# Latent and f weight tiles taken alternately in the projection front of a hybrid attention and HGRN2 layer

### What does this kernel compute?

```python
h = rmsnorm(x, norm_mix_pre[i])                       # x (512, 1024)
z = h @ w_in[i]
cq, ckv, kr, hq, hff, hfb, hi, hg = jnp.split(z, IN_SPLITS, axis=-1)   # 256, 128, 32, 5 x 512
a = rmsnorm(mla(cq, ckv, kr, ...), att_out_norm[i])   # attention from normed latents
r = hgrn2(hq, hff, hfb, hi, hg, lbs[0, i], lbs[1, i], ...)   # f = lb + (1 - lb) * sigmoid(hf); recurrence
mix = jnp.concatenate([a, r], axis=-1) @ w_o[i]
x = x + rmsnorm(mix, norm_mix_post[i])
...                                                   # squared-ReLU MLP, per-layer embedding with a gate
```

### What does the change do?

Latent and f tiles stand alternately in the list of tiles, and each pair is used k by k: latent rows of k, f rows of k, then k + 1. The first f tile, as the first latent tile, is loaded and split in halves. x's rows (`x_all`) are loaded behind the last f tile, and ScalarE still squares them. A one-element Sigmoid stands before the last pair. The reading of the latent bank moves from in front of the f tiles into `MIDDLE`, its squares behind the use of the first g tile. The loads of `w_q` and `w_kv` move three tiles back.

```diff
-TILES = [(k, j) for k in KINDS for j in range(COUNT[k])]
+TILES = [(k, j) for j in range(KD // 2) for k in ("lat", "f")] + [(k, j) for k in KINDS[2:] for j in range(COUNT[k])]
...
+HALVED = 2
...
 MIDDLE = """
-    high.g2 low.g2 lat_turn sig.0 use.g0 kr_copy high.g3 use.g1 sig.1 low.g3 high.h0 use.g2 sig.2 low.h0 use.g3
-    lat_copy use.h0 sig.4 decay.0 proj.0 high.h1 decay.1 proj.1 proj_act.0 high.h2 low.h1 proj.2 proj_act.1 proj.3
-    high.h3 proj_dve.2 low.h2 use.h1 proj_act.2 high.q0 proj_dve.3 use.h2 low.h3 proj_act.3 high.q1 proj.4 q_rot
-    use.h3 proj_act.4 low.q0 high.q2 proj.5 proj_dve.4 sig.3 use.q0 low.q1 proj_act.5 high.q3 proj_dve.5 proj.6
...
+    high.g2 low.g2 lat_read high.g3 low.g3 use.g0 lat_sq lat_root use.g1 high.h0 low.h0 use.g2 sig.0 lat_norm
+    high.h1 use.g3 low.h1 use.h0 sig.1 high.h2 lat_turn kr_copy lat_copy low.h2 use.h1 sig.2 high.h3 proj.0
+    decay.0 proj.1 sig.4 proj_act.0 low.h3 proj_act.1 use.h2 proj.2 decay.1 high.q0 proj.3 proj_act.2 proj_dve.2
+    low.q0 use.h3 proj_act.3 proj_dve.3 high.q1 proj.4 q_rot high.q2 proj_act.4 proj.5 proj_dve.4 sig.3 use.q0
...
 def schedule():
...
-    s.append(("first_half",))
-    for k in range(KD):
-        s.append(("xs", k))
-        if k in (0, 1, 3, 5):
-            split((0, 1, 3, 5).index(k))
-    use("lat", 0, ahead=False)
-    use("lat", 1)
-    s += [("x_sq", 0), ("x_sq", 1), ("bounds",)]
-    use("lat", 2)
-    s += [("x_sq", 2), ("x_sq", 3), ("x_root",)]
-    use("lat", 3)
-    s += [("lat_read",), ("lat_root",)]
-    use("f", 0)
-    s += [("lat_norm",)]
-    use("f", 1)
-    use("f", 2)
-    n = FIRST["f"] + 3
-    s += [("use", n, None)]
+    def both(j):
+
+        for i in range(2):
+            s.extend([("use", 2 * j, (None, i)), ("use", 2 * j + 1, (None, i))])
+
+    s += [("half", 0), ("xs", 0), ("half", 1)]
+    split(0)
+    s.append(("xs", 1))
+    split(1)
+    both(0)
+    s.append(("xs", 2))
+    split(2)
+    s.append(("xs", 3))
+    split(3)
+    both(1)
+...
+    s.append(("bounds",))
+    split(6)
+    split(7)
+    both(2)
+    s += [("x_sq", 0), ("x_sq", 1)]
+    split(8)
+    s += [("x_sq", 2), ("x_sq", 3)]
+    split(9)
+    s.append(("x_root",))
+    s.append(("sig_table",))
+    both(3)
...
-            sp.dma_start(raw[0][:, 0:LAT + Q_LORA], w_stream[0, :, 0:LAT + Q_LORA]).then_inc(half_loaded, 16)
-            for k in range(KD):
+            sp.dma_start(raw[0][:, 0:LAT + Q_LORA], w_stream[0, :, 0:LAT + Q_LORA]).then_inc(half_loaded[0], 16)
+            sp.dma_start(xt[:, 0, :], x_t[0:P, :]).then_inc(x_loaded[0], 16)
+            sp.dma_start(raw[1][:, 0:BANK], w_stream[STREAM_AT["f"], :, 0:BANK]).then_inc(half_loaded[1], 16)
+            load(0)
+            for k in range(1, KD):
                 sp.dma_start(xt[:, k, :], x_t[k * P:(k + 1) * P, :]).then_inc(x_loaded[k], 16)
-                if k in (0, 1, 3, 5):
-                    load((0, 1, 3, 5).index(k))
+                load(k)
...
-            load(4)
             for t in range(CHUNKS):
                 sp.dma_start(x_all[:, t, :], x_rows[t * P:(t + 1) * P, :]).then_inc(rows_loaded[t], 16)
-                if t == 1:
-                    load(5)
-            load(6)
-            load(7)
-            for n in range(8, NT):
+            for n in range(KD, NT):
                 load(n)
-                if n == FIRST["g"] + 2:
+                if n == FIRST["h"] + 1:
                     sp.dma_start(w_q[:, :, :], w_uq.rearrange("(k p) c -> p k c", p=P)).then_inc(uq_loaded, 16)
...
+                elif kind == "sig_table":
+                    act.wait_ge(filled, 2)
+                    act.activation(one_col[:, :], minus_half[:, 0:1], ACT.Sigmoid)
...
+                elif kind == "lat_sq":
                     act.wait_ge(x_squared, CHUNKS)
                     act.wait_ge(lat_read, 1)
                     act.activation(front_junk[:, 0:Q_LORA], cq[:, :], ACT.Square, scale=float(Q_LORA) ** -0.5,
...
-                if part is None:
+                if part is None or part == (None, 1):
                     last.then_inc(used, 1)
```

More of the change, by code:

```diff
@@ L54 @@
 KINDS = ["lat", "f", "g", "h", "q", "hg", "v", "wo", "ple", "up", "down", "gate"]
-FIRST = {k: sum(COUNT[j] for j in KINDS[:n]) for n, k in enumerate(KINDS)}
-TILES = [(k, j) for k in KINDS for j in range(COUNT[k])]
+TILES = [(k, j) for j in range(KD // 2) for k in ("lat", "f")] + [(k, j) for k in KINDS[2:] for j in range(COUNT[k])]
 NT = len(TILES)
-END = {k: FIRST[k] + COUNT[k] for k in KINDS}
+FIRST = {k: TILES.index((k, 0)) for k in KINDS}
+END = {k: TILES.index((k, COUNT[k] - 1)) + 1 for k in KINDS}
+HALVED = 2
 RAW = 7
@@ L133 @@
 MIDDLE = """
-    high.g2 low.g2 lat_turn sig.0 use.g0 kr_copy high.g3 use.g1 sig.1 low.g3 high.h0 use.g2 sig.2 low.h0 use.g3
-    lat_copy use.h0 sig.4 decay.0 proj.0 high.h1 decay.1 proj.1 proj_act.0 high.h2 low.h1 proj.2 proj_act.1 proj.3
-    high.h3 proj_dve.2 low.h2 use.h1 proj_act.2 high.q0 proj_dve.3 use.h2 low.h3 proj_act.3 high.q1 proj.4 q_rot
-    use.h3 proj_act.4 low.q0 high.q2 proj.5 proj_dve.4 sig.3 use.q0 low.q1 proj_act.5 high.q3 proj_dve.5 proj.6
-    use.q1 decay.2 proj_act.6 high.hg0 proj.7 low.q2 proj.8 proj_act.7 decay.4 high.hg1 use.q2 proj_dve.8 proj.9
@@ new lines @@
+    decay.0 proj.1 sig.4 proj_act.0 low.h3 proj_act.1 use.h2 proj.2 decay.1 high.q0 proj.3 proj_act.2 proj_dve.2
+    low.q0 use.h3 proj_act.3 proj_dve.3 high.q1 proj.4 q_rot high.q2 proj_act.4 proj.5 proj_dve.4 sig.3 use.q0
+    low.q1 proj_act.5 high.q3 proj_dve.5 proj.6 use.q1 decay.2 proj_act.6 high.hg0 proj.7 low.q2 proj.8 proj_act.7
+    decay.4 high.hg1 use.q2 proj_dve.8 proj.9 high.hg2 low.q3 proj.10 proj_dve.9 use.q3 low.hg0 proj.11 q_sig
+    proj_dve.10 high.hg3 use.hg0 job.0 low.hg1 high.v0 proj_dve.11 use.hg1 q_mul low.hg2 xq.0 high.v1 job.1
@@ new lines @@
+    use.hg2 job.2 low.hg3 xq.2 high.v2 decay.3 xq.1 use.hg3 score.0 low.v0 hg_sig high.v3 score.1 value.1.0 low.v1
+    hg_mul ln.2 ln.1 value.1.1 max.0 ln.3 value.1.2 low.v2 exp.0 value.1.3 max.1 exp.1 log.2 value.1.4 low.v3
+    value.1.5 log.1 p_turn.0 value.1.6 first.0 p_copy.0 p_turn.1 value.1.7 first.1 value_read.1 mix_keys.1
+    p_copy.1 value.2.0 value.2.1 pv.0 score.2 k_sum max.2 exp.2 value.2.2 pv.1 score.3 level.0 max.3 exp.3
+    grow_keys.0 mix_keys.2 value.2.3 p_turn.2 level.1 pick.0 p_copy.2 value.2.4 p_turn.3 grow.0 p_copy.3 value.2.5
@@ new lines @@
+    log.3 pv.2 score.4 max.4 exp.4 late_loads grow_keys.1 mix_keys.3 value.2.6 pv.3 score.5 level.2 pick.1 max.5
+    exp.5 grow.1 value.2.7 job.3 value_read.2 job_exp.3 p_turn.4 p_copy.4 own_load value.3.0 p_turn.5 p_copy.5
+    kd.3 grow_keys.2 mix_keys.4 level.3 pick.2 job.4 job_exp.4 grow.2 value.3.1 pv.4 score.6 max.6 exp.6 kd.4
+    value.3.2 pv.5 score.7 max.7 exp.7 grow_keys.3 mix_keys.5 level.4 pick.3 job.5 job_exp.5 grow.3 value.3.3
+    p_turn.6 p_copy.6 kd.5 value.3.4 p_turn.7 p_copy.7 grow_keys.4 mix_keys.6 level.5 pick.4 value.3.5 grow.4 pv.6
@@ new lines @@
+    value.3.6 pv.7 grow_keys.5 mix_keys.7 level.6 pick.5 value.3.7 grow.5 att_mul att_sq att_root value_read.3
+    value.0.0 level.7 att_scale value.0.1 state.0 high.wo0 pick.6 value.0.2 state.1 low.wo0 grow.6 s_copy a_turn.0
+    value.0.3 high.wo1 s_add a_high.0 low.wo1 a_low.0 value.0.4 pick.7 value.0.5 high.wo2 low.wo2 value.0.6
+    value.0.7 high.wo3 value_read.0 use.wo0 low.wo3 o.0 o.1 high.wo4 low.wo4 o_sq.0 o_root.0 use.wo1 o_sq.1
+    o_root.1 high.wo5 o_gate.0 o_gate.1 use.wo2 o_scale.0 o_scale.1 a_turn.1 a_turn.2 low.wo5 a_high.1 a_low.1
@@ L158 @@
+    a_high.2 use.wo3 a_low.2 high.wo6 use.wo4 low.wo6 p_high high.wo7 use.wo5 low.wo7 p_low high.ple0 mix_sq.0
+    use.wo6 low.ple0 mix_gain.0 high.ple1 use.wo7 low.ple1 high.up0 low.up0
 """
@@ L172, in use @@
         s.append(("use", n, None))
-    s.append(("first_half",))
-    for k in range(KD):
-        s.append(("xs", k))
-        if k in (0, 1, 3, 5):
-            split((0, 1, 3, 5).index(k))
-    use("lat", 0, ahead=False)
-    use("lat", 1)
-    s += [("x_sq", 0), ("x_sq", 1), ("bounds",)]
-    use("lat", 2)
-    s += [("x_sq", 2), ("x_sq", 3), ("x_root",)]
-    use("lat", 3)
-    s += [("lat_read",), ("lat_root",)]
-    use("f", 0)
-    s += [("lat_norm",)]
-    use("f", 1)
-    use("f", 2)
-    n = FIRST["f"] + 3
-    s += [("use", n, None)]
+    def both(j):
[11 more added lines that the diff above has]
+    both(1)
+    s.append(("xs", 4))
+    split(4)
+    s.append(("xs", 5))
+    split(5)
+    s.append(("xs", 6))
+    s.append(("xs", 7))
+    s.append(("bounds",))
[9 more added lines that the diff above has]
+    both(3)
     for word in MIDDLE.split():
@@ L373, in trunk_kernel @@
         rows_loaded = [sem(f"rows_loaded{t}") for t in range(CHUNKS)]
-        half_loaded, half_high, half_low, turns_loaded = (sem(n) for n in ("half_loaded", "half_high", "half_low", "turns_loaded"))
+        half_loaded = [sem(f"half_loaded{n}") for n in range(HALVED)]
```

(36 more changed lines are left out.)

### What does the profiler show before the change?

How to read it: one execution, slowest core, us unless ns; L and a number is a source line. 1 busy time by engine, 2 the same in 40 slices (tenths; PEclk the granted TensorE clock), 3 DMA queues, 4 the chain that set the end, 5 groups by cost and what they waited for, 6 DMA issues and landing times.

```text
span 275.5 us, 3573 instructions; the slowest of 8 cores (272.7 to 275.5 us)
## 1 busy us (share of the span) xinstructions
PE 257.7 (94%) x1232; PEld 204.3 (74%) x1232; DVE 209.4 (76%) x262; ACT 187.0 (68%) x280; POOL 39.0 (14%) x48
## 2 busy tenths in 40 slices
PE   8799997799998999999979999999999999999990
PEld 6698676557675787889767668888888888888770
DVE  1573481969999756484788999889898989986964
ACT  4566872687579434354648798898888778774861
POOL 1000220950033000001011203230303000001001
PEclk9999999799999999999999999999999999999997
DMA  6999996999698305778249959999999999999002
GB/s 104 317 306 334 324 313 215 338 341 282 208 234 247 133 0 146 256 186 267 83 165 264 325 171 250 330 324 337 335 333 346 281 307 349 309 344 333 14 2 77
DMA packets 20483, 67.71 MB, mean 246 GB/s; under 512 B 2416, under 2 KB 3312, under 8 KB 20464
## 3 DMA queue, kind: packets, MB, share of 16 engines
q1 hardware_dynamic: 19024, 64.06, 74.2%
q10 hardware_dynamic: 1120, 2.75, 3.4%
q0 software_dynamic: 320, 0.66, 0.9%
HBM read 66.41 MB, written 0.53 MB: 243 GB/s over the span
## 4 chain that ended last, share of the span: by engine, by line
PE 64%; DVE 14%; DMA 12%; SPq 4%; issue 3%; ACT 1%; POOL 1%; DVEq 1%; POOLq 0%
PE ps L1099 16%; PE ps L1101 16%; PE ps L1103 16%; DMA raw<-in_w_stream 12%; DVE low L829 8%; PE ps L1217 3%; PE ps L1357 2%; PE ps L1323 2%; PE ps L1313 2%; SPq L481 1%; SPq L464 1%; PE ps L1256 1%; PE ps L1397 1%; PE ps L1339 1%; DVE k_t L887 1%
## 5 line engine op out<-in xcount | busy, mean ns | idle before, releaser
L829 DVE TENSOR_TENSOR low<-raw,high 128x1024 fp32r<-128x1024 f32 (+2 forms) x110 | 134.4, 1249 | 24.7 <-ACT high L580 24.5
L580 ACT ACTIVATE high<-raw 128x1024 fp32r<-128x1024 f32 (+2 forms) x110 | 112.8, 1052 | 24.7 <-PE ps L1103 13.6
L1099 PE MATMUL ps<-high,hh 128*128 128x512 f32 (+2 forms) x116 | 49.6, 427 | 6.0 <-DVE low L829 4.1
L1101 PE MATMUL ps<-low,hh 128*128 128x512 f32 (+2 forms) x116 | 43.7, 377 | 0.0
L1103 PE MATMUL ps<-high,hl 128*128 128x512 f32 (+2 forms) x116 | 43.6, 376 | 0.0
L1099 PEld LDWEIGHTS ps<-high,hh 128*128 128x128 f32 x116 | 22.3, 193 | 13.9 <-DVE low L829 7.8
L1101 PEld LDWEIGHTS ps<-low,hh 128*128 128x128 f32 x116 | 22.3, 192 | 4.6 <-issue 1.9
L1099 PE MATMUL ps<-high,u_high 128*128 128x512 f32 x64 | 25.6, 401 | 0.0
L1103 PEld LDWEIGHTS ps<-high,hl 128*128 128x128 f32 x116 | 22.3, 192 | 4.1
L1103 PE MATMUL ps<-high,u_low 128*128 128x512 f32 x64 | 25.2, 394 | 0.0
L1101 PE MATMUL ps<-low,u_high 128*128 128x512 f32 x64 | 25.1, 393 | 0.0
(11 more groups left out here) (212 smaller groups left out, 394.0 us busy)
## 6 DMA issues: line engine op xcount, KB each, us to landing
raw<-in_w_stream SPq DMA_DIRECT2D x106, 512.0 KB, 10.0
xt<-in_x_t SPq DMA_DIRECT2D x8, 256.0 KB, 8.6
x_all<-in_x_rows SPq DMA_DIRECT2D x4, 512.0 KB, 14.1
gains<-in_gain_rows ACTq DMA_DIRECT2D x3, 512.0 KB, 7.3
raw<-in_w_stream SPq DMA_DIRECT2D x3, 416.0 KB, 9.0
w_q<-in_w_uq SPq DMA_DIRECT2D x1, 768.0 KB, 20.8
w_kv<-in_w_ukv SPq DMA_DIRECT2D x1, 512.0 KB, 21.0
lb<-lb_kept POOLq DMA_DIRECT2D x1, 512.0 KB, 11.7
```

What stands on the lines that cost most here:

```text
L580: act.activation(high[n % PAIRS][:, cols], raw[slot][:, cols], ACT.Copy).then_inc(high_made, 1)
L829: dve.tensor_tensor(low[n % PAIRS][:, cols], raw[raw_slot(n)[0]][:, cols], high[n % PAIRS][:, cols].bitcast(F32), ALU.subtract).then_inc(l ...
L1099: pe.matmul(out, act_high, w_high[:, cols], start=start, stop=False)
L1101: pe.matmul(out, act_high, w_low[:, cols], start=False, stop=False)
```

### How long did it take before?

| what | before |
|---|---|
| time, median of 3 | 278.0 us (277.64 to 278.23) |
| the profiled execution | 277.26 us, span of its slowest core 275.5 us |
| spans of the 8 cores | 272.7 to 275.5 us |
| busy share | PE 94%, VectorE 76%, ScalarE 68%, GpSimd 14% |
| DMA, mean over the span | 246 GB/s |
| chain that ended last | PE 64%, VectorE 14%, DMA 12% |

### What was expected?

Bound by weight transfers and tile order to about 50 us, then by VectorE to 90, behind that TensorE; TensorE's 4 to 5 us gain is nearly all taken back by late bounds, about 0.8 us stays: 277.2 us, between 274.9 and 279.1.

### Faster or slower?

Change in run time: +2.0%.

The kernel after takes 283.79 us (median of 4 runs, 282.57 to 284.56) against 278.11 us before (277.64 to 278.23): ratio 1.0195, 95% interval 1.0157 to 1.0233. It is slower by 5.7 us. The profiled execution took 283.21 us, its slowest core 281.4 us, against 277.26 and 275.5.

What follows compares the result with a forecast made beforehand.

Steps and rivals of the forecast that it cites:

- this chain: Reading of the latent bank near 37.7 us, load of the bounds near 43.3, first operation on them 55.1, decay 0 at 56.1.
- the wait in front of decay 0: VectorE, in program order: some 5 us idle, since decay 0 cannot start before 56.1 us instead of 51.07.
- The front ends earlier: Alternating latent and f tiles on TensorE: the front ends near 38.7 us instead of 41.28, without starving from the fourth k on.
- The latents are read at 37.7 us: Reading of the latent bank, before at 31.38, waits for the last latent tile near 36.6 and a weight copy: 37.7.
- From the reading of the latents to the load of the bounds 5.6 us, and 11.8 to the first operation on them: Bounds load issued near 43.3 us, behind 4.7 us as before plus the copy for g3; first operation on the bounds 55.1.
- From decay 0 to the third copy of keys 7.4 us: VectorE has 7.4 us of work from 56.1 to the fifth projection copy: 63.5 against 64.37 before.
- the fifth projection copy: VectorE's copy forecast at 63.5 us against 64.37 before, marking that about 0.8 us of gain stays.
- TensorE would be 4 to 5 us earlier, with the h tiles following without a hole: On TensorE behind the front: g tiles are there, h follows without the hole (3.3 us before), 4 to 5 us earlier.
- way to the other side: Bounds land two or three microseconds later; TensorE, stopped behind the missing h tile, resumes at a lower clock: 279.0 us.

### Why was the prediction wrong?

The main cause of the 5.7 us: the load of the forget gate's lower bounds hangs, in GpSimd's program, behind the root of the latents' mean squares, and the change moved that root by 10 us (load issued at 46.75 instead of 36.80, mean of the eight cores). From its issue to the first operation on the bounds it took 10.2 to 12.5 us in every trace. So VectorE stood 7.7 us on the slowest core in front of decay 0, its first product with the bounds, and everything behind that in program order came late: the third copy of keys out of PSUM by 5.8 us on the mean, the end of the span by 6.1. With this load alone issued early (37.5 to 40.2 us), the changed kernel took 286.57 us against 286.05 for the kernel before on the same chip, ratio 1.0012 (0.9975 to 1.0048). With this load alone made late (45.4 us on the mean), the old kernel took 294.47 us against 286.05, and its third copy of keys came 6.6 us later.

The prediction, 277.2 us with a range of 274.9 to 279.1, named this chain and the wait in front of decay 0, but took it to eat only the gain. Point by point:

- **The front ends earlier: held, near enough.** Forecast 38.7 us for the end of the f tiles; the first g matmuls stand at 39.2, against 41.28 before for what followed the f tiles. TensorE did not wait for x any more.
- **The latents are read at 37.7 us: this step failed.** It was 41.79. The forecast let ScalarE read them behind the last latent tile and one copy of a weight tile. But ScalarE did its program in order: it waited 3.25 us for the first g tile, whose copy the change puts between x's squares, then did the last two squares, a second copy, a table load of 1.28 us and a third copy. With all four squares placed ahead of the g tiles' copies the reading started at 39.63 on the slowest core, the third copy of keys came 3.0 us earlier on the mean, and the kernel took 280.46 us instead of 283.79. The Trainium skill, "PSUM — Partial Sum Buffer", section "Engine vs sequencer instructions", has the queues of ScalarE, VectorE and GpSimd as strictly first in, first out. The trace agrees: the third square, whose rows could be squared at 31.16 in the run with the squares first, ran at 36.09 behind the g tile.
- **From the reading of the latents to the load of the bounds 5.6 us, and 11.8 to the first operation on them: held.** Measured 5.7 (41.79 to 47.47) and 11.6 (47.47 to 59.05). So decay 0 came at 60.20 instead of 56.1, late by just the error of that reading.
- **From decay 0 to the third copy of keys 7.4 us: too short by 2.4.** It (what the prediction calls the fifth projection copy) lay 9.76 behind, from 60.20 to 69.96. The operations are those that were counted, but four of them took 2.3 us longer: the two decay products 1.11 and 1.10 us instead of 0.68, a subtraction of a weight tile 1.57 instead of 1.22, one product of a rotation 1.40 instead of 0.28 on the slowest core before. GpSimd ran its operations on the bounds beside them; that this is the reason is shown below for the rotation, and not shown for the others. The two errors, 4.1 and 2.4, sum to the 6.5 us between the copy at 63.5 that was forecast and the 69.96 measured.
- **TensorE would be 4 to 5 us earlier, with the h tiles following without a hole: this step failed too.** With the load of the bounds issued early the changed kernel was no faster than before. The hole had moved with the loads of the two up-projection weights. Before, the fourth g tile was loaded right behind them and landed 22.6 us after its issue; now it is the third h tile, 20.8 us from issue to landing at 50.80, and ScalarE waited 3.50 us for it. DMA ran at a share of 0.98 from 40 to 60 us. No run moved these two loads, so what another place for them would give stays open.

The prediction's way to the other side, bounds that land two or three microseconds later for 279.0 us, was the right side with too small a price: it priced a later landing, and the load was also issued 4.2 us later than forecast (47.47 instead of 43.3). TensorE's lower clock behind a missing h tile, its other half, came as well, but VectorE did not wait for TensorE there.

### What carries over to other kernels?

When a stage is moved, follow each short side chain that hangs on it (here root, a 512 KB load, one multiply) to its first reader, and compute its issue time from the program order of every engine on it, in-order waits included, before crediting the stage with a gain. A load whose data has long been there (the store of the bounds was issued at 29.54 us and landed 6.2 us later, the load left at 47.47) belongs in front of the wait that it does not need, and work that is ready belongs in front of a split that waits for a transfer. Where one engine carries the chain without a break, as VectorE does here from 60.20 to 95.62 us, one marker on it, here the third copy of keys, measures every variant: the rest of the span stayed 211.3 to 211.7 us on the mean at the same clock.

### What did the runs show of the hardware?

Single VectorE operations took longer beside GpSimd's. In after, of two equal products of a rotation, the one that met a GpSimd cast took 1.40 us and the next 0.28; the slow one ended 0.15 us behind the cast (69.38 and 69.23):

```profile
67.98 1.40 DVE L854 TENSOR_TENSOR rot_b<-q_row,columns_sb 128x128 f32<-128x128 f32 x1
69.31 0.28 DVE L855 TENSOR_TENSOR rot_b<-q_row,columns_sb 128x128 f32<-128x128 f32 x1
...
68.18 1.05 POOL L543 CAST level_mask<-mask_words 128x1024 uint8<-128x1024 f32 x1
```

(The times are those of VectorE's and GpSimd's timelines; all eight cores show 1.40.) On the four cores of before where the cast met one of the two products, it took 1.12 to 1.60. In both runs with the bounds loaded early the cast was over before the two products began, and both took 0.28 us on all 16 cores. The Trainium skill, "SBUF — State Buffer", section "Who interferes with whom", has VectorE and GpSimd share a pair of ports under an exclusive lock, and names a VectorE instruction with two inputs in SBUF beside a GpSimd instruction that reads SBUF as a case of it. The trace agrees with the lock by the end of the product right behind the cast; by its row the product had begun 0.20 us before the cast, so the rows do not tell which of the two held the lock first.

TensorE's granted clock fell in the new hole. It was 0.50 from 63 to 66 us, the lower of its two levels, 1.2 GHz, behind 5.21 us of waiting, and 1.00 again from 69 us (windows of after: the stretch, its length, busy us of PE, PEld, DVE, ACT and POOL with their counts, then clock, DMA share and GB/s):

```profile
60.00:63.00 3.00, 0.00 (x0) 0.00 (x0) 2.77 (x3) 1.24 (x2) 3.00 (x3) 0.78 1.05 294
63.00:66.00 3.00, 2.78 (x7) 2.13 (x8) 2.94 (x5) 0.28 (x1) 2.92 (x2) 0.50 0.94 318
66.00:69.00 3.00, 3.00 (x6) 0.97 (x4) 3.00 (x4) 1.11 (x2) 2.90 (x4) 0.58 0.33 108
69.00:72.00 3.00, 2.44 (x12) 1.50 (x11) 2.97 (x6) 2.20 (x5) 0.23 (x1) 1.00 0.54 169
```

Its price did not reach the end here: VectorE had no wait for TensorE from decay 0 to the third copy. With the load of the bounds issued early it came closer. There the clock was 0.50 from 54 to 57 us on the slowest core, behind the 2.4 us that TensorE waited; the eight matmuls of the query projection took 4.51 us instead of 2.74, and VectorE waited 1.46 us for TensorE.
